# Loads of small tables, biases and fills moved one stage earlier, with one resident expert-weight slot given up for their room

## The edit

Transfers are issued in an earlier function, and the semaphores are split so that nobody waits for more than it reads.

- Start: `g1` has its own semaphore `d_g1`, and L512 waits for that alone. POOL waits for the first x tile and `g1` before it issues `wv`, `wqb`, `wkvb`. `wqk` and `wlr` are issued in POOL's loop at tile 1.
- Gate: `waug` and `zb` are loaded by SP in stage 1, behind the x load of tile 3, on `d_gate`. `zb` now lies at the end of memory. The list tables and the fill go behind the masks of stage 3.
- Output: `g2`, `rbias`, `tri`, `rtc`, `ent` are loaded by SP in stage 3, behind the four x tiles; `wr` by POOL at step 200 of 273.
- Room: those tables take 6,144 bytes of what was ring space. `NEARLY` is 2 in place of 3, `NPRE` 7 in place of 8 and `NRING` 9 in place of 10. ACT issues the weights of experts 2 to 6 (five, as before), SP those of 7 and 8 at the end of stage 4, and from expert 9 on in stage 5.

```diff
-        zb = A("zb", [128, 8], F32)
+        zb = A("zb", [128, 8], F32, at=SB_END - 64)
...
-        NEARLY = 3
+        NEARLY = 2
...
-        A.reset(E1 + 16384 + 12288 * NEARLY)
+        A.reset(E1 + 16384)
+        g2 = A("g2", [128, D], F32)
+        ent = A("ent", [128, NT, 2, 2], I32)
...
+        W0 = A.mark()
+        A.reset(W0 + 12288 * NEARLY)
...
-        ring_at = [E1 + 16384 + 12288 * k for k in range(NEARLY)]
+        ring_at = [W0 + 12288 * k for k in range(NEARLY)]
...
@@ sp_proj
-                    e.dma_start(out=g1[:, :], in_=bcast_row(g1_d, D)).then_inc(s("d_gm"), 16)
+                    e.dma_start(out=g1[:, :], in_=bcast_row(g1_d, D)).then_inc(s("d_g1"), 16)
...
+                if t == 3:
+                    e.dma_start(out=waug[96:128, :], in_=waug_d[:, :]).then_inc(s("d_gate"), 16)
+                    e.dma_start(out=zb[:, 0:4], in_=zb_d[:, :]).then_inc(s("d_gate"), 16)
@@ scale_x
-                    e.wait_ge(s("d_gm"), 48)
+                    e.wait_ge(s("d_g1"), 16)
@@ pool_proj
+            e.wait_ge(s("d_xt0"), 16)
+            e.wait_ge(s("d_g1"), 16)
             e.dma_start(out=wv[:, :, :], in_=wv_d[:, :, :]).then_inc(s("d_wup"), 16)
...
-            e.dma_start(out=wqk[:, :, :], in_=wqk_d[:, :, :]).then_inc(s("d_wgla"), 16)
-            e.dma_start(out=wlr[:, :, :], in_=wlr_d[:, :, :]).then_inc(s("d_wgla"), 16)
-            e.wait_ge(s("d_gm"), 48)
+            e.wait_ge(s("d_gm"), 32)
...
+                if t == 1:
+                    e.dma_start(out=wqk[:, :, :], in_=wqk_d[:, :, :]).then_inc(s("d_wgla"), 16)
+                    e.dma_start(out=wlr[:, :, :], in_=wlr_d[:, :, :]).then_inc(s("d_wgla"), 16)
@@ sp_gate is gone; pe_gate, dve_gate
-            e.wait_ge(s("d_cgla"), 80)
+            e.wait_ge(s("d_gate"), 32)
@@ pool_att
+                if n == 200:
+                    e.wait_ge(s("p_pv"), 384)
+                    e.dma_start(out=wr[:, :, 0:4], in_=wrg_d.ap().rearrange("(c p) n -> p c n", p=128)).then_inc(s("d_wo"), 16)
+                    e.dma_start(out=wr[:, :, 4:36], in_=wre_d.ap().rearrange("(c p) n -> p c n", p=128)).then_inc(s("d_wo"), 16)
@@ pe_out
-            e.wait_ge(s("d_wo"), 16)
+            e.wait_ge(s("d_wo"), 48)
```

More of the change, by code:

```diff
@@ L201, in build @@
         smask = A("smask", [128, 512], BF16)
-        zb = A("zb", [128, 8], F32)
+        zb = A("zb", [128, 8], F32, at=SB_END - 64)
+        assert A.off <= SB_END - 64
         lrT = [A("lrT%d" % i, [128, 512], F32, at=L0 + 2048 * i) for i in range(2)]
@@ L241, in build @@
         hb2 = hbF.bitcast(BF16)
-        A.reset(E1 + 16384 + 12288 * NEARLY)
+        A.reset(E1 + 16384)
+        g2 = A("g2", [128, D], F32)
+        ent = A("ent", [128, NT, 2, 2], I32)
+        entg = ent.bitcast(F32)
+        wr = A("wr", [128, 8, 36], BF16)
+        rbias = A("rbias", [128, 36], F32)
+        tri = A("tri", [128, 128], BF16)
+        onesb = A("onesb", [128, 128], BF16)
+        rtc = A("rtc", [128, 128], F32)
+        W0 = A.mark()
+        assert W0 <= E1 + 24576
+        A.reset(W0 + 12288 * NEARLY)
         hsF = A("hs", [128, NHS, HW], F32)
@@ L250, in build @@
         LQg = LQ.bitcast(F32)
[L251 to L257, removed]
         ssq2 = A("ssq2", [128, NT], F32)
@@ L1141, in sp_att @@
             e.dma_start(out=goc[:, :], in_=go_d[:, :]).then_inc(s("d_cout"), 16)
+            e.dma_start(out=bass.AP(lst, 0, [[128, CAP], [1, 128]]), in_=li_d[:, :]).then_inc(s("d_cgla"), 16)
+            e.dma_start(out=bass.AP(lst, 32 * S_LEN * 4, [[2, 128], [1, 2]]), in_=li_d[0:128, 0:2]).then_inc(s("d_cgla"), 16)
+            e.dma_start(out=bass.AP(h2_d, S_LEN * HW, [[128 * HW, NDUM // 128], [HW, 128], [1, HW]]),
+                        in_=bass.AP(zero_d, 0, [[0, NDUM // 128], [HW, 128], [1, HW]])).then_inc(s("d_cgla"), 16)
             for b in range(NXB):
@@ L1145, in sp_att @@
                 e.dma_start(out=X[:, b, :], in_=x_d[b * 128:(b + 1) * 128, :]).then_inc(s(X1[b][0]), 16)
+            e.dma_start(out=g2[:, :], in_=bcast_row(g2_d, D)).then_inc(s("d_crt"), 16)
+            e.dma_start(out=rbias[:, 0:4], in_=bcast_row(brg_d, 4)).then_inc(s("d_crt"), 16)
+            e.dma_start(out=rbias[:, 4:36], in_=bcast_row(bre_d, 32)).then_inc(s("d_crt"), 16)
+            e.dma_start(out=tri[:, :], in_=tri_d[:, :]).then_inc(s("d_crt"), 16)
+            e.dma_start(out=rtc[:, :], in_=rtc_d[:, :]).then_inc(s("d_crt"), 16)
+            e.dma_start(out=ent[:, :, :, :], in_=ent_d.ap().rearrange("p (t k w) -> p t k w", t=NT, k=2)).then_inc(s("d_crt"), 16)
             e.wait_ge(s("p_pv"), 512)
@@ L1174, in sp_out @@
         def sp_out(e):
-            e.dma_start(out=g2[:, :], in_=bcast_row(g2_d, D)).then_inc(s("d_crt"), 16)
-            e.dma_start(out=rbias[:, 0:4], in_=bcast_row(brg_d, 4)).then_inc(s("d_crt"), 16)
-            e.dma_start(out=rbias[:, 4:36], in_=bcast_row(bre_d, 32)).then_inc(s("d_crt"), 16)
-            e.dma_start(out=tri[:, :], in_=tri_d[:, :]).then_inc(s("d_crt"), 16)
-            e.dma_start(out=rtc[:, :], in_=rtc_d[:, :]).then_inc(s("d_crt"), 16)
-            e.dma_start(out=ent[:, :, :, :], in_=ent_d.ap().rearrange("p (t k w) -> p t k w", t=NT, k=2)).then_inc(s("d_crt"), 16)
             for t in range(NT):
@@ L1199, in pool_out @@
         def pool_out(e):
-            e.wait_ge(s("d_wo"), 16)
-            e.dma_start(out=wr[:, :, 0:4], in_=wrg_d.ap().rearrange("(c p) n -> p c n", p=128)).then_inc(s("d_wo"), 16)
-            e.dma_start(out=wr[:, :, 4:36], in_=wre_d.ap().rearrange("(c p) n -> p c n", p=128)).then_inc(s("d_wo"), 16)
             e.memset(onesb[:, :], 1.0).then_inc(s("g_set"), 1)
-            e.wait_ge(s("d_cgla"), 80)
+            e.wait_ge(s("d_cgla"), 48)
             for q, (t0, n) in enumerate(GRP):
@@ L1457, in pool_exp @@
         def pool_exp(e):
-            e.wait_ge(s("d_cgla"), 160)
+            e.wait_ge(s("d_cgla"), 128)
             for b in range(NHB):
```

7 lines of the change are left out of this document (1 added, 6 removed).

## What the kernel has to compute

```
h = rms_norm(x, norm1_gain)
proj = h @ w_in                                   # GLA q,k,v,gate,decay | MLA q,kv,rope
g   = log_sigmoid(lowrank @ gk_w + gk_b) / 16     # decay gates, two directions
gla = rms_norm(gla_fwd(q,k,v,g_f) + gla_bwd(q,k,v,g_b)) * silu(gate)
mla = softmax(rope(q) @ rope(k).T / sqrt(96)) @ v # 8 heads, dense, 2048 x 2048
x   = x + concat(gla, mla) @ w_out
h   = rms_norm(x, norm2_gain)
group = argmax(h @ w_router_group + b)            # 4 groups
top2  = top_k(softmax((h @ w_router_expert + b)[group]), 2)   # 8 experts each
x   = x + sum over the 2 experts of gate * (silu(h @ Wg) * (h @ Wu)) @ Wd
```

## Where the time went without the edit

| | us |
|---|---|
| median of 3 runs | 1189.68 (1181.9 to 1193.96) |
| span of the profiled execution, slowest core (2) | 1185.9 |
| spans of the other cores | 1158.6 to 1180.5 |
| PE busy / ACT / DVE / POOL on core 2 | 773.9 / 554.3 / 479.7 / 399.9 |

### Profiler output for the unedited kernel

The page is one execution under the profiler, slowest core; times in us unless marked ns, Lnnn a source line. Parts: engine busy times, 40 slices in busy tenths (PEclk is TensorE's granted clock), DMA queues, the critical chain, the costliest instruction groups (busy, mean ns, idle before and its releaser), DMA issues.

```text
span 1185.9 us, 18053 instructions; the slowest of 8 cores (1158.6 to 1185.9 us)
## 1 busy us (share of the span) xinstructions
PE 773.9 (65%) x5084; PEld 411.9 (35%) x5170; DVE 479.7 (40%) x948; ACT 554.3 (47%) x935; POOL 399.9 (34%) x560
## 2 busy tenths in 40 slices
PE   0566762187789788888888866685028456664571
PEld 0244442022234333333333322343026335453451
DVE  1476773066504545653653562366232111111120
ACT  1477773055547687876786751353014122231230
POOL 2245544023207634423423311004524333242441
PEclk9989996578799999999998897997559787987885
DMA  8479766445415576679998127997128999999976
GB/s 159 117 128 157 145 100 106 74 72 105 73 22 90 90 107 100 99 135 139 112 126 110 20 112 206 354 280 219 28 64 223 256 253 261 239 261 253 252 143 108
DMA packets 58312, 174.84 MB, mean 147 GB/s; under 512 B 11413, under 2 KB 11925, under 8 KB 57685
## 3 DMA queue, kind: packets, MB, share of 16 engines
q0 software_dynamic: 27680, 90.89, 47.7%
q1 hardware_dynamic: 27657, 74.93, 21.4%
q10 hardware_dynamic: 2880, 7.87, 2.1%
HBM read 198.47 MB, written 85.71 MB: 240 GB/s over the span
## 4 chain that ended last, share of the span: by engine, by line
PE 33%; DMA 25%; DVE 15%; issue 13%; ACT 5%; another core or an unknown queue 2%; POOL 2%; SPq 1%; DVEq 1%; ACTq 0%; POOLq 0%
DMA out<-yq,LQ 8%; PE pb L968 8%; PE pb L987 7%; DMA hs<-h_rows,LT 7%; PE pb L1531 3%; DMA zb<-gk_b 3%; DMA X<-x 3%; DMA gcol<-g_col 2%; PE pb L698 2%; DVE rcb L1098 2%; ACT pbuf L1013 1%; PE pb L830 1%; PE pb L678 1%; PE pb L884 1%
## 5 line engine op out<-in xcount | busy, mean ns | idle before, releaser
L1013 ACT ACTIVATE pbuf<-pb 128x1024 bf16<-128x1024 f32 x256 | 251.9, 1024 | 87.8 <-PE pb L968 86.4
L968 PE MATMUL pb<-qhT,khT 96*128 96x512 bf16 x512 | 157.9, 392 | 9.6 <-ACT pbuf L1013 9.3
L987 PE MATMUL pb<-pbuf,vo 128*128 128x512 bf16 x478 | 150.5, 392 | 10.4 <-DVE rcb L1086 8.2
L1580 ACT ACTIVATE xT<-pb 128x1024 bf16<-128x1024 bf16 x32 | 32.8, 1024 | 194.6 <-PE pb L1508 149.3
L1448 POOL DMA_INDIRECT out<-yb,LT x32 | 50.9, 1590 | 163.5 <-DVE yb L1625 90.7
L314 POOL DMA_DIRECT2D w_bf<-w_exp x96 | 52.1, 544 | 156.2 <-PE pb L968 148.9
L1531 PE MATMUL pb<-xT,wsl 128*128 128x160 bf16 x1024 | 95.9, 256 | 0.0
L1531 PEld LDWEIGHTS pb<-xT,wsl 128*128 128x128 bf16 x1024 | 87.9, 110 | 9.0 <-issue 2.7
L987 PEld LDWEIGHTS pb<-pbuf,vo 128*128 128x128 bf16 x512 | 50.7, 100 | 74.1 <-issue 20.6
L1625 DVE TENSOR_SCALAR yb<-pb,LT 128x512 f32<-128x512 f32 x32 | 24.0, 751 | 124.6 <-PE pb L1542 122.5
L1210 POOL DMA_INDIRECT lists<-ent,posA x32 | 31.8, 993 | 111.5 <-DVE posA L1416 102.3
(11 more groups left out here) (270 smaller groups left out, 1500.8 us busy)
## 6 DMA issues: line engine op xcount, KB each, us to landing
w_bf<-w_exp POOLq DMA_DIRECT2D x96, 512.0 KB, 7.1
wsl<-w_bf SPq DMA_DIRECT2D x108, 384.0 KB
xt<-x SPq DMA_DIRECT2D x16, 512.0 KB, 6.0
X<-x SPq DMA_DIRECT2D x16, 512.0 KB, 8.2
out<-X SPq DMA_DIRECT2D x16, 512.0 KB, 7.4
wsl<-w_bf ACTq DMA_DIRECT2D x20, 384.0 KB
h_rows<-hb SPq DMA_DIRECT2D x16, 256.0 KB, 6.1
wo<-w_out POOLq DMA_DIRECT2D x1, 2048.0 KB
```

The lines of the kernel that those rows point to most:

```text
L968: ins = e.matmul(PA[n % 2][:, g * 512:(g + 1) * 512], lhsT=khT[0:96, h, k * 128:(k + 1) * 128], rhs=qhT[0:96, h, qsl], start=True, stop=True)
L987: e.matmul(P[4 + g][:, :], lhsT=vw, rhs=pbuf[m % 4][:, g * 512:(g + 1) * 512], start=k == 0, stop=k == 15).then_inc(s("p_pv"), 1)
L1013: e.activation(out=pbuf[n % 4][:, :], in_=PA[n % 2][:, :], func=AF.Exp, scale=scale).then_inc(s("a_p"), 1)
L1580: e.activation(out=xT[:, i % 8, :, 0:MAIN], in_=Pb[tr_no(i) % 2][:, :].rearrange("p (c n) -> p c n", c=8), func=AF.Copy).then_inc(s("a_xT" ...
```

## On the chip

Faster: a run takes 3.4% less time than it did.

The changed kernel took 1146.51 us (median of 4 runs, 1142.33 to 1156.11), the kernel before beside it 1191.82 (4 runs, 1181.9 to 1204.16): a ratio of 0.9658, 95% interval 0.9614 to 0.9703. That is 7.9 us above the forecast of 1138.6 and inside its range. A second set of runs on another chip gave 0.9597 (0.9551 to 0.9642). Each ratio leaves out slow runs, most of them with the cores of one die at a lower granted clock, while a median in us is that of all runs, so the two need not divide out.

What follows compares the result with a forecast made beforehand. No engine was taken as full; three DMA waits (gcol at the start, zb at the first barrier, ent at the second) were the target. -13.3 - 35.3 - 8 + 5.5 = -51.1 from 1189.7 gives 1138.6 us, range 1125 to 1153.

Steps and rivals of the forecast that it cites:

- first barrier: Between stages 1 and 2: PE no longer waits for zb, -35.3 us, bounds -30 and -36.
- rival (a): Start: held-back weights are late, PE waits at its first wv product, gain 7 not 13.3: 1145 us; chance 0.15.
- (b): Last two stages: output keeps 4 of its 8, the nine-slot ring costs 10.8: 1148 us; chance 0.17.
- (d): First barrier: another load or late wqk holds PE for some 15 of the 35 us: 1154 us; chance 0.05.
- (c): Experts and first barrier: nine-slot ring costs nothing and PE's clock restarts full: 1129 us; chance 0.13.
- Start, -13.3: Start and tile loop: first scaling 14.3 us earlier, 1 us charged for wqk and wlr; bounds -7 and -14.3.
- Into attention, 0 to +2: Entry of stage 3: masks still first in SP's queue, so nought, at most +2 us if the fill's packets mix in.
- Rival (e): Attention: PE's clock falls without the rest at the barrier, slower than before, about 1205 us at 0.78; chance 0.03.
- Output, -8: Second barrier and output: DVE's first add no longer waits for tables, -8 us, bounds -4 and -10.
- experts, +5.5: Experts' stage: one weight load moved into full DMA engines costs +5.5 us, bounds 0 and +10.8.
- Routing, 0: Routing and its token lists keep their order: nought.

Runs made afterwards that it cites:

- gate part alone: Kernel before, with only waug and zb loaded at tile 3, list tables and fill left behind the first barrier: 1160.76 us, ratio 0.9643.
- memset first: Changed kernel, with POOL's fill of vo with ones put ahead of its wait for the first x tile and g1: 1158.11 us, ratio 0.9663.
- four edits: Changed kernel with vo memset early, list tables and fill late, third early slot back with g2 behind the second barrier, wqk and wlr behind wkvb: 1144.78 us, ratio 0.953.
- fill last: Changed kernel, with list tables and the 1.3 MB fill issued behind the x tiles and small tables of attention: 1152.63 us, ratio 0.9597.
- tables alone: Kernel before, with only the small tables, wr and g2 loaded in attention, and two early slots: 1192.64 us, ratio 0.9974.
- ring of nine alone: Kernel before, with two early weight slots and a ring of 9, no table moved: 1199.17 us, ratio 1.0048.
- changed kernel run again: The changed kernel itself, nothing altered, run once more on another chip beside the kernel before: 1147.55 us, ratio 0.9597.
- three edits: Changed kernel with vo memset ahead of POOL's wait, list tables and fill late, third early slot back with g2 behind the second barrier: 1146.24 us, ratio 0.9569.
- fourth edit: wqk and wlr issued right behind wkvb, added to the three edits on the changed kernel: 1144.78 us, ratio 0.953.
- wqk behind: Changed kernel, with wqk and wlr issued right behind wkvb and not at tile 1: 1152.06 us, ratio 0.9546.

## Looking back

### Why the prediction was right, and which sizes were off

The time fell inside the range, and the first barrier, the largest term, was right. But 1146.5 is outside the 5 us around 1138.6 that the forecast claimed for itself, and the number alone would speak for rival (a) at 1145 or (b) at 1148, whose mechanisms did not come. The terms one by one, by the table:

- **First barrier, -35.3.** Measured -36.7 in the change, the same in the gate part alone. Nothing took the wait's place, and PE does not wait for `wg`, so (d) fell. The clock was 0.50 in the ten us behind the barrier and in the six ahead of it, so the clock's part of (c) did not come; the prediction's own row, with the clock at 0.50 before the gap, had pointed that way. (With the clock's 4.4 us the forecast would be 1134; the 1133 in the prediction is a slip.) The Trainium skill (TensorE: Matmul & The Clock Gate, section "Why this matters for your kernels") asks for no idle gap between bursts; here closing one brought the length of the gap and no faster matmuls.
- **Start, -13.3 with the loop in it.** This step was mis-sized: measured -10.3 and +5.3, so -5.0. The first scaling was to end on DVE's own 18.6. But POOL's memset, which ran at 3.94 us before, now stood behind POOL's wait and fell on DVE's chain: a step of 0.29 us took 4.29. The prediction named the three loads queued behind that wait and not the memset. With the memset first the gain is 14.1, against 14.3 worked out. The other half is the loop: 1 us had been charged for `wqk` and `wlr` beside the x tiles, and it is 5 to 7. Right behind `wkvb` they cost 0.9 us in the loop (148.8 against 147.9), though 3.0 in the four edits (150.9). Rival (a) put the start at -7, near the -5.0 measured, but not by its mechanism: `wkvb`, issued at 16.99, landed 11.8 us later, at 28.8, ahead of 37.80, where PE first used one of the three that had been held back.
- **Into attention, 0 to +2.** This too was mis-sized: +4.6 (and +4.0 in the second profile). The masks do stand first in SP's queue, but a 0.5 KB row landed after 5.9 to 12.5 us, by core, with the fill behind it, and 5.0 to 5.4 before. The first sixteen exponentials took 28.8 us in place of 24.9 (mean of the cores), the next sixteen 18.8 in both, so 3.9 of the 4.6 are lost at the entry; with the fill last they took 25.1. The queue order that was read as cover was none. Rival (e) had the clock stretch the whole stage: its mean there was 0.93 before and 0.92 in the changed kernel, and the rest of the stage, behind the first sixteen exponentials, took 349.7 and 350.5 us, so 0.8 us is the most that it can claim.
- **Output, -8; experts, +5.5.** Measured -8.2 and +6.3; with the tables alone -8.2 and +6.2, and +7.8 with the ring of nine alone. Rival (b) had output give half back, which it did not, and (c) had the slot free, which it is not.
- **Routing, 0.** Here -1.7, with the pause on the other die. All twelve profiles have it, that of the kernel before too, so it isn't the change's doing. It is not of one length, though: routing took 64 to 67 us by the mean of the cores in five of the variants and 60 to 63 in the other kernels.

The four terms of the sum come to -43.6 by the table (-36.7, -5.0, -8.2, +6.3), and the entry of attention takes 4.6 back: -39.0, which is what the mean of the cores shows (-39.1) and 12 us less than the 51.1 forecast. The parts measured by themselves give gate -37.1, start -6.9, tables -0.6, together -44.6. The 5.5 between that and the whole is about the loss at the entry of attention (+4.0 to 4.6), which only the whole has, as only there the fill stands behind the masks; with the uncertainties of four lines in it, that match is likely and not shown.

That the time came nearer to the forecast than the terms did is in part luck. The prediction was made on core 2, and the medians of that core went from 1192.8 to 1146.0, which is 46.8, 7.7 more than the mean of the cores. In the profiles of the kernel before and of the changed kernel run again, core 2 took 34.7 and 26.5 us behind its last down product; 8.2 us less lie there, in a stretch for which the prediction had no term. In the first set of runs the forecast's core was no longer the last one: cores 7, 7 and 6 were, and in the profiled one of these the pause in routing lay on their die.

The slowest core, 2, gives back part of what the edits bring behind its last down product: it takes 24 to 36 us there, the others 15 to 23, as it alone has the extra part shown under the three edits, with 2.4 to 12.9 us of waiting for its weights. Left open: what holds GpSimd's issue of those weights back and how much of the time hangs on it, since no run changed it; what sets the length of the pause in routing, which no run takes away; and why the fourth edit brought 2.5 and not 6 us once the memset was out of the way.

### What to carry to other kernels

A wait put ahead of three loads moves everything behind it in that queue: list all of it, fills too, and look which engine is in the middle of a chain when they now run. A transfer that is first in its queue is not safe from what is issued right behind it; put bulk that nobody awaits behind the last small load that somebody does. When freed time shows in every stage and not in the total, compare each core's median: trades of 8 and 6 us can nearly cancel (tables against slot), and the last core can have work of its own that your edits do not reach.

### What the runs showed of the hardware

- DVE and GpSimd in each other's way: a `TENSOR_SCALAR` of 128x256 f32 took 0.29 us, and 4.29 beside a GpSimd memset of 3.57 us. The memset was no longer than alone (3.59 at 3.94 us before). The Trainium skill (SBUF — State Buffer, section "Who interferes with whom") says that such an operation of VectorE can need the port pair it shares with GpSimd, and that the loser is blocked outright; the blocking is as the rows have it. It also says that the one to issue first wins; here VectorE's step has the earlier start (16.94 against 17.51) and ended behind the memset all the same (21.23 against 21.08), with three issues of loads on GpSimd just ahead. So the start of a record does not tell who had the ports. Where the memset's record began first, the trace agrees with the section: on core 2 with the fill last the memset ran from 18.02 to 21.56, and a step that began at 19.35 ended at 21.71.
- A 0.5 KB load with 1.3 MB issued right behind it from the same engine landed in 5.0 to 13.4 us over the cores of the four profiles with that order (changed, changed again, memset first, wqk behind), without that in 4.9 to 7.4.
- In routing, DVE on the four cores of one die stood idle for 13 to 36 us in all, up to 22.2 at a time, in waits over 5 us that the profile puts down to another core, and on those of the other die for none, in each of the twelve profiles. It was the die of cores 0 to 3 in eleven and of cores 4 to 7 in the first profile of the changed kernel. GpSimd was writing the token lists on both dies then; that the writes are the cause was not tried.
